# A two-layer decoder with 32 experts: rows gathered in quarters and turned by VectorE, gathers issued six positions ahead, and experts in interleaved order

**Profile.** How to read it: one execution, slowest core, us unless ns; L and a number is a source line. 1 busy time by engine, 2 the same in 40 slices (tenths; PEclk the granted TensorE clock), 3 DMA queues, 4 the chain that set the end, 5 groups by cost and what they waited for, 6 DMA issues and landing times. The chain is left out here.

```text
span 1271.7 us, 17296 instructions
## 1 busy us (share of the span) xinstructions
PE 1036.7 (82%) x5929; PEld 703.9 (55%) x5930; DVE 451.3 (35%) x916; ACT 292.4 (23%) x483; POOL 241.7 (19%) x435
## 2 busy tenths in 40 slices
PE   2889989886896798977899299999966899888970
PEld 1789867764454454544575177775544445444640
DVE  3742366525336222222211624431362222222114
ACT  3313346553100111111111632210001111111111
POOL 2120220302000233323222200000001323322222
PEclk9999989888898799999999699999977999999995
DMA  8022302341205499999985713326063999999925
GB/s 219 2 66 90 98 13 67 133 184 81 99 33 232 149 402 403 400 398 390 407 327 157 240 50 99 107 100 273 34 231 132 391 398 400 401 405 403 352 77 198
DMA packets 101389, 274.77 MB, mean 216 GB/s; under 512 B 18571, under 2 KB 57611, under 8 KB 84941
## 3 DMA queue, kind: packets, MB, share of 16 engines
q1 hardware_dynamic: 87804, 252.19, 52.7%
q0 software_dynamic: 9856, 16.94, 3.9%
q10 hardware_dynamic: 3664, 4.76, 1.1%
HBM read 263.75 MB, written 25.03 MB: 227 GB/s over the span
## 5 line engine op out<-in xcount | busy, mean ns | idle before, releaser
L686 PE MATMUL ps<-ring,work 128*64 128x256 f32 (+1 forms) x1984 | 257.7, 388 | 43.2 <-DMA ring<-in_moe_w_down 32.3
L686 PEld LDWEIGHTS ps<-ring,work 128*64 128x64 f32 (+1 forms) x1984 | 166.6, 145 | 117.8 <-issue 56.3
L813 PE MATMUL ps<-hT_r,ring_r 128*128 128x512 f32 x512 | 168.0, 405 | 4.3 <-DVE work_r L1348 2.4
L1486 DVE TENSOR_TENSOR work<-work,ps 128x256 f32<-128x256 f32 x64 | 27.0, 421 | 306.7 <-ACT work L1072 306.7
L703 PE MATMUL ps<-ring,work 128*64 128x512 f32 (+1 forms) x496 | 132.3, 606 | 0.7 <-issue 0.2
L813 PE MATMUL ps<-ring_r,hT_r 128*128 128x256 f32 x640 | 118.5, 287 | 3.9 <-DVE ring_r L1354 3.6
L813 PEld LDWEIGHTS ps<-hT_r,ring_r 128*128 128x128 f32 x512 | 99.1, 194 | 29.9 <-issue 4.8
L1077 ACT ACTIVATE work<-ps 128x1024 f32<-128x1024 f32 x64 | 65.6, 1024 | 197.6 <-PE ps L703 194.8
L1950 POOL DMA_INDIRECT pair_rows<-work,half_now x57 | 58.1, 1020 | 251.2 <-issue 251.2
L813 PEld LDWEIGHTS ps<-ring_r,hT_r 128*128 128x128 f32 x640 | 100.9, 194 | 4.5 <-issue 4.3
L672 PE MATMUL ps<-ident,work 128*128 128x128 f32 x512 | 75.7, 293 | 32.4 <-DMA work<-xn_rows,tok_now 26.3
(11 more groups left out here) (250 smaller groups left out, 1179.3 us busy)
## 6 DMA issues: line engine op xcount, KB each, us to landing
ring<-in_moe_w_gate SPq DMA_DIRECT2D x62, 1024.0 KB, 13.3
ring<-in_moe_w_up SPq DMA_DIRECT2D x62, 1024.0 KB, 15.7
ring<-in_moe_w_down SPq DMA_DIRECT2D x62, 1024.0 KB, 15.3
ring<-in_ab_w_in SPq DMA_DIRECT2D x14, 1024.0 KB, 7.9
ring<-in_c_w_in SPq DMA_DIRECT2D x24, 512.0 KB, 6.3
work<-pair_rows SPq DMA_DIRECT2D x8, 1024.0 KB, 8.0
x_sb<-in_x SPq DMA_DIRECT2D x8, 512.0 KB, 5.0
ring<-in_ab_w_out SPq DMA_DIRECT2D x2, 2048.0 KB, 10.1
```

Of the source, the lines that this page charges most:

```text
L686: mm = pe.matmul(o.rearrange("s (g f) -> s g f", g=2), xt[:, k, 0:SMALL if small else CAP], rhs, start=(k == 0), stop=(k == KT - 1))
L813: mm = pe.matmul(out, a, b, start=(k == 0 and n == 0), stop=(k == KT - 1 and n == 2))
L1486: dve.tensor_tensor(hid_v.rearrange("p (f c) -> p f c", f=FT), sil_v.rearrange("p (f c) -> p f c", f=FT), ps[:, bank, :].rearrange("p (f g ...
```

**Old kernel.**

| | before |
|---|---|
| median of 3 runs | 1276.69 us (1274.01 to 1277.22) |
| profiled execution | 1273.53 us, span 1271.7 us |
| mean granted TensorE clock | 0.931 of full |
| PE, DVE, ACT, POOL busy | 82%, 35%, 23%, 19% of the span |
| first experts stage: first gather to `fence` | 416.22 to 704.8 us |
| second experts stage: ends with `fence` | 1240.3 us |
| gathers, scatters in all | 64, 64 (57 of these in half rows) |

**Reference program.**

```python
def hier_moe(x, w_rg, b_rg, w_re, b_re, w_gate, w_up, w_down):
    B, S, D = x.shape                                   # 1, 512, 1024
    xt = x.reshape(B * S, D)
    g_prob = jax.nn.softmax((xt @ w_rg + b_rg), axis=-1)            # 4 groups
    g_val, g_idx = lax.top_k(g_prob, 1)
    e_logits = (xt @ w_re + b_re).reshape(-1, N_GROUPS, EXPERTS_PER_GROUP)   # 8 in a group
    e_sel = jnp.take_along_axis(e_logits, g_idx[:, :, None], axis=1)[:, 0]
    e_val, e_idx = lax.top_k(e_sel, 2)
    e_w = jax.nn.softmax(e_val, axis=-1)
    within = jnp.sum(jax.nn.one_hot(e_idx, EXPERTS_PER_GROUP) * e_w[..., None], axis=1)
    gates = (g_val * jax.nn.one_hot(g_idx[:, 0], N_GROUPS))[:, :, None] * within[:, None, :]
    y = jnp.zeros_like(xt)
    for g in range(N_GROUPS):
        hg = jax.nn.silu(jnp.einsum('td,edf->tef', xt, w_gate[g])) * jnp.einsum('td,edf->tef', xt, w_up[g])
        y = y + jnp.einsum('tef,efd->td', hg * gates[:, g, :, None], w_down[g])     # FF is 256
    return y.reshape(B, S, D)
```

**Patch.**

1. Order: position p = 4 i + b of the loop is expert i + 8 b in place of expert p, for weights, gathers, products and scatters.
2. Gather: `xn_rows` is seen as 2048 rows of a quarter (256 numbers, 1 KB). Four indirect DMAs an expert, each for 32 slots: partition 32 q + s gets quarter q of the token in slot s. They are issued for all 128 slots whatever the expert's count, without the branches and the load of the count. Indices out of bounds, those of empty slots, move nothing.
3. Turn: VectorE turns these rows in 32x32 blocks from SBUF to SBUF, then multiplies the gain in, in place. TensorE's eight transposes an expert are gone. VectorE turns two positions ahead.
4. Pool issues the gathers of positions 4 and 5 ahead of the loop, and in the loop those of p+6 ahead of the scatter of p.
5. Routing: the placing products run tile by tile, with one-hots of 4 x 128 columns for the pieces.

```diff
+BLK = 32
+SETS = CAP // BLK
+PIECE = D // SETS
...
+AHEAD = 2
...
+        def expert_at(i, b):
+            return i + b * EG
...
+            def place_tile(layer, t):
+                pe.wait_ge(slot_hot_ready, 4 * layer + t + 1)
+                for k in range(2):
+                    for j in range(SETS):
+                        mm = pe.matmul(ps[:, 4, j * 2 * NE:(j + 1) * 2 * NE], at_piece[t % 2][:, k, j, :],
+                                       id_hot[:, t, k, 0:2, :].rearrange("p i e -> p (i e)"),
+                                       start=t == 0 and k == 0 and j == 0,
+                                       stop=t == TT - 1 and k == 1 and j == SETS - 1)
+                mm.then_inc(pieces_done, 1)
+                pe.wait_ge(half_hot_ready, 4 * layer + t + 1)
+                for col, hot_at in ((HALF_COL, at_half), (PAIR_COL, at_slot)):
                     for k in range(2):
-                        mm = pe.matmul(ps[:, bank, 0:2 * NE], hot_at[:, t, k, :],
-                                       id_hot[:, t, k, :, :].rearrange("p i e -> p (i e)"),
-                                       start=(t == 0 and k == 0), stop=(t == TT - 1 and k == 1))
-                mm.then_inc(slots_done, 1)
+                        mm = pe.matmul(ps[:, 6, col:col + 2 * NE].rearrange("p (i e) -> p i e", i=2),
+                                       hot_at[:, t, k, :], id_hot[:, t, k, 0:2 + k:1 + k, :],
+                                       start=t == 0 and k == 0 and col == HALF_COL,
+                                       stop=t == TT - 1 and k == 1 and col == PAIR_COL)
+                if t == TT - 1:
+                    mm.then_inc(slots_done, 1)
...
+                place_tile(layer, 0)
                 rank_tile(layer, TT - 2)
+                place_tile(layer, 1)
+                place_tile(layer, 2)
                 rank_tile(layer, TT - 1)
-                pe.wait_ge(x_ready, 8 * layer + TT)
-                place_ids(at_slot, 4, (slot_hot_ready, 4 * (layer + 1)))
                 count_experts()
-                place_ids(at_half, 5, (half_hot_ready, 4 * (layer + 1)))
+                place_tile(layer, 3)
...
-                def turn(i, b):
-                    g = base + i * RING + b
-                    pe.wait_ge(xg_loaded[b], rows_before + 16 * i + 16)
-                    if not (isinstance(g, int) and g == 0):
-                        pe.wait_ge(xgT_ready, g)
-                    transpose_rows(xg[:, b, :], gT_done)
...
+                if t >= 2:
+                    dve.wait_ge(pieces_done, 4 * layer + t - 1)
                 for k in range(2):
-                    ins = dve.tensor_scalar(at_slot[:, t, k, :], iota_slot[:, :], rank[:, t, k:k + 1], None,
-                                            ALU.is_equal)
+                    ins = dve.tensor_scalar(at_piece[t % 2][:, k].rearrange("p j s -> p (j s)"), iota_piece[:, :],
+                                            rank[:, t, k:k + 1], None, ALU.is_equal)
...
+                dve.wait_ge(pieces_done, 4 * layer + TT)
+                placed = ps[:, 4, 0:SETS * 2 * NE].rearrange("p (j i e) -> p j i e", j=SETS, i=2)
+                link(dve.tensor_scalar(piece_f[:, :, :], placed[:, :, 1, :], float(SETS), quarter_of[:, 0:1],
+                                       ALU.mult, ALU.add))
+                dve.scalar_tensor_tensor(out=slot_piece[:, :, :], in0=placed[:, :, 0, :], scalar=float(SETS),
+                                         in1=piece_f[:, :, :], op0=ALU.mult, op1=ALU.add).then_inc(slots_ready, 1)
...
+                def turn_rows(i, b, early):
                     g = base + i * RING + b
-                    dve.wait_ge(gT_done, g + 1)
+                    rows = xg[:, b, :].rearrange("p (j c k) -> p j k c", j=SETS, k=KT)
+                    columns = xgT[:, b % 2].rearrange("p k (j s) -> p j k s", j=SETS)
+                    dve.wait_ge(xg_loaded[b], rows_before + 64 * i + 64)
                     if not (early and layer == 0):
                         dve.wait_ge(gu_done, g - 1)
-                    gathered_gain(layer, xgT[:, b % 2], xgT_ready)
+                    dve.transpose(columns, rows).then_inc(xg_turned, 1)
+                    dve.wait_ge(xg_turned, g + 1)
+                    dve.tensor_tensor(xgT[:, b % 2], xgT[:, b % 2],
+                                      g_ffn[:, layer, :].unsqueeze(2).to_broadcast([P, KT, P]),
+                                      ALU.mult).then_inc(xgT_ready, 1)
...
-                gain_of(0, 0, True)
+                for b in range(2):
+                    turn_rows(0, b, True)
                 def body(i, first, last):
                     for b in range(RING):
                         hidden_of(i, b, first)
-                        if b < RING - 1:
-                            gain_of(i, b + 1, first and b == 0)
+                        hidden_T_of(i, b, first)
+                        if b + 2 < RING:
+                            turn_rows(i, b + 2, False)
                         elif not last:
-                            gain_of(i + 1, 0, False)
-                        hidden_T_of(i, b, first)
+                            turn_rows(i + 1, b + 2 - RING, False)
...
+            def gather_set(layer, b, j):
+                pool.indirect_dma_start(
+                    out=xg[:, b, j * PIECE:(j + 1) * PIECE], out_offset=None,
+                    in_=xn_dram[layer].rearrange("r (n c) -> (r n) c", n=SETS),
+                    in_offset=bass.IndirectOffsetOnAxis(ap=piece_now[:, b, j:j + 1], axis=0),
+                    bounds_check=last_piece, oob_is_err=False).then_inc(xg_loaded[b], 16)
...
-                def gather_step(e, b):
-                    pool.tensor_copy(tok_now[:, b:b + 1], slot_tok[:, layer, bass.ds(e, 1)]).then_inc(tok_copied, 1)
-                    pool.wait_ge(tok_copied, base + e + 1)
+                def gather_step(i, b):
+                    e = expert_at(i, b)
+                    pool.tensor_copy(piece_now[:, b, :], slot_piece[:, :, bass.ds(e, 1)].rearrange(
+                        "p j o -> p (j o)")).then_inc(tok_copied, 1)
+                    pool.wait_ge(tok_copied, base + i * RING + b + 1)
                     pool.sem_inc(indirect_turn, 1)
-                    count = tokens_of(layer, e)
-                    with pool.If(count > SMALL):
-                        gather(layer, tok_now[:, b:b + 1], xg[:, b, :], xg_loaded[b])
+                    for j in range(SETS):
+                        gather_set(layer, b, j)
+                for b in range(XB):
+                    gather_step(0, b)
+                pool.wait_ge(pairs_ready, layer + 1)
+                def gather_ahead(i, b):
+                    pool.wait_ge(xg_turned, base + i * RING + b - XB + 1)
+                    gather_step(i, b)
+                for b in range(AHEAD):
+                    gather_ahead(1, b)
+                def scatter_step(i, b):
+                    e = expert_at(i, b)
+                    g = base + i * RING + b
+                    pool.tensor_copy(half_now[:, b:b + 1], slot_half[:, bass.ds(e, 1)])
+                    pool.tensor_copy(pair_now[:, b:b + 1], slot_pair[:, bass.ds(e, 1)]).then_inc(
+                        pair_copied, 1)
+                    pool.wait_ge(y_ready, g + 1)
+                    pool.wait_ge(pair_copied, g + 1)
+                    pool.sem_inc(indirect_turn, 1)
+                    with pool.If(tokens_of(layer, e) > SMALL):
+                        scatter(layer, pair_now[:, b:b + 1], y_sb[:, b % 2, :], y_stored[b % 2])
                     with pool.Else():
-                        with pool.If(count > TINY):
-                            gather(layer, tok_now[0:SMALL, b:b + 1], xg[0:SMALL, b, :], xg_loaded[b])
-                        with pool.Else():
-                            gather(layer, tok_now[0:TINY, b:b + 1], xg[0:TINY, b, :], xg_loaded[b])
-                for b in range(XB):
-                    gather_step(b, b)
-                pool.wait_ge(halves_ready, layer + 1)
-                def body(i, first, last):
+                        scatter_halves(layer, half_now[:, b:b + 1], y_sb[:, b % 2, 0:512], y_stored[b % 2])
+                def body(i, rounds_left):
                     for b in range(RING):
-                        e = i * RING + b
-                        pool.tensor_copy(half_now[:, b:b + 1], slot_half[:, layer, bass.ds(e, 1)])
-                        pool.tensor_copy(pair_now[:, b:b + 1], slot_pair[:, layer, bass.ds(e, 1)]).then_inc(
-                            pair_copied, 1)
-                        pool.wait_ge(y_ready, base + e + 1)
-                        pool.wait_ge(pair_copied, base + e + 1)
-                        pool.sem_inc(indirect_turn, 1)
-                        with pool.If(tokens_of(layer, e) > SMALL):
-                            scatter(layer, pair_now[:, b:b + 1], y_sb[:, b % 2, :], y_stored[b % 2])
-                        with pool.Else():
```

(124 more changed lines are left out.)

1 line of the change is left out of this document (removed).

**Predicted.** Weight loads were taken to bound the experts stage, TensorE its end; gains of 17 and 10 us less 8 made 19, taken as 18 for Pool's load, so 1259 us, 8 times in 10 between 1243 and 1288.

**After the run.** Run time went up by 3.0%.

The kernel after the change takes 1315.35 us (median of 4 runs, 1311.66 to 1317.74) against 1276.8 us before (4 runs): a ratio of 1.0304, with a 95% interval of 1.0273 to 1.0335. It is slower, by 38.5 us.

A forecast was written before the change was run, and what follows sets the result against it.

The forecast's parts named there:

- The step that failed: Experts stage, Pool: five issues in place of two, with copies, branch and register load, about 8.2 us an expert against 8.5 for loads.
- The head of a stage: Start of each stage: four gather issues in place of one and wider routing one-hots, about 2 us a layer before first weight slot frees.
- The sum: Both layers' gains less the costs: 17 + 10 - 8 = 19 us, taken as 18 since Pool's load eats some.
- The interleaved order: Near each stage's end: large experts every fourth, so TensorE keeps up; expert 30 starts about 14 us earlier, second layer 8 us.
- 1 KB pieces: Gathers, DMA engines: rows in pieces of 1 KB may cost 2 us a layer.
- The rival of the prediction: Both stages: 0.3 us more around each issue makes Pool the bound, about 9.5 us an expert, 1295 us; slower overall given 0.18.

**Why the prediction was wrong.**

The prediction was 1259 us, faster; the kernel takes 1315.35 us, 3.0% slower. The main cause is Pool: it issues four gathers and a scatter for every expert one after the other, and that takes longer than the expert's weights take to load. With two of the four gather issues of every expert left out (slots 64 to 127 are then not gathered), and turns and multiplies as they are, the kernel took 1244.4 us, 71 us less, with the DMA share back at 1.02.

- **The step that failed: Pool was put at about 8.2 us an expert against 8.5 us for the loads, so that the loads would stay the bound.** Both numbers were off, and their order is what decides. An undisturbed round of Pool takes 8.81 us: 5.97 for a copy and four gathers (1.00 to 1.05 us each, with gaps of 0.79 and three of 0.30), 2.84 for the scatter. Five issues of 0.99 us make 4.95 of the forecast 8.2 and leave 3.25 us for all that is around them; measured, this is 3.7 us. Disturbed rounds bring the mean to 9.41 us in the first stage and 9.44 in the second. The loads ran at 8.04 us with two gather issues less. Each stage lost about 1.1 us at each position against the 8.33 of before, 27 us over 25 positions of the first.
- **A term was missing: VectorE's gain multiply now reads two SBUF operands, and delays Pool.** A gather that meets it took up to 2.07 us in place of 1.00. With the turn written to PSUM, so that the multiply read one operand there, the mean gather fell from 1107 to 1012 ns, 24.2 us over 256, and the kernel took 1288.89 us, 26.5 us less. The turn itself, 2.03 us, did no such harm. The Trainium skill says in "GPSIMD Engine Reference", section Specifications, that GpSimd's SBUF interfaces are shared with VectorE and contend with its instructions "in a 2-port perf mode or with two SBUF inputs". The trace agrees: a gather took 1.00 us beside the multiply that reads PSUM, and 2.02 us beside the one with two SBUF inputs.
- **The head of a stage was put at about 2 us; for Pool it was 21.5.** The first products start 3 us later in the first stage (425.94 against 423.00 us), about as forecast. But Pool issues the gathers of six positions, at 5.9 to 7.4 us each, and of one more, ahead of the first scatter: it comes at 461.91 us and not at 440.39. ScalarE's copies wait for the two result buffers meanwhile. The sum had only counted the first gather. The late first scatter is not by itself what costs the time, since what is gathered early need not be gathered at the end: with the scatter put first and gathers four ahead, the first scatter came at 441.87 us, the last six positions took 49.7 us in place of 26.1, and the kernel took 1351.91 us. There VectorE waited 254.4 us for rows, 23.8 after the change.
- **The interleaved order was put at about 14 us in the first layer and 8 in the second; it was worth 12 to 17 us in all, and only with gathers far ahead.** Put back to the order of number, the changed kernel took 1332.29 us, 17 us more, and the one with two gather issues less 12.3 us more. The last six positions of the first stage took 26.1 us where they had taken 52.0 before the change, and 37.0 with the order put back, so the order is only a part of this. The order alone, on the kernel before, took 1280.76 us against 1275.78 for the kernel before beside it, a ratio of 1.0037: with a gather issued 5 us before its turn TensorE waited 51.3 us for rows in place of 26.3 and could not catch up between large experts.
- **1 KB pieces were put at 2 us a layer for the DMA engines, and were of little weight.** The packets that Pool issues took 51 us of the 16 engines' time in place of 50, and the weights' packets 671 in place of 670: about 2 us in both layers together. What they could cost beyond that was not tested alone.
- **The rival of the prediction was the right one, at too low a price.** It gave 9.5 us an expert for Pool and 1295 us. The pace came out at 9.41 us, near its 9.5 partly by luck: the undisturbed round was 8.81 us, and of the other 0.60 us, 0.38 went when the multiply read one operand from PSUM (9.03 us). It did not speak of the multiply or of the late head of each stage.

TensorE's clock was granted at 0.887 in place of 0.931 of full over the span, and the gate and up products took 437 ns in place of 388 in the mean. This did not set the time: the kernel with two issues less had 0.907 and 417 ns, both worse than the kernel before, and was the fastest of all.

**What to carry to other kernels.**

When work moves to an engine that was 19% busy, add up one full round of that engine in the new form, every issue with the gap before it, and compare it with the round of what bounds the stage: here 9.4 against 8.0 us, which Pool's busy share of 36% of the span doesn't tell. Halve the count of issues as an experiment before tuning around them: here two issues less at 1.3 us each gave 71 us. Look at what else such an experiment takes away: this one also removed packets from the DMA engines, and the shares of the queues had to show that this was of no weight. When data is prefetched by an engine that also drains results, vary the lead as well: an order of work that should even out the load gave nothing here while the gathers came only just in time, and 12 to 17 us with gathers six positions ahead.

**What the runs showed of the hardware.**

- Where VectorE runs no multiply with two SBUF operands, an indirect gather costs Pool about 1.0 us whatever it moves: 0.95 us for one gather of at most 64 whole rows before the change, 1.00 us for each set of 32 slots in quarters, also those whose slots are all empty. Between back-to-back issues 0.30 us pass, after a copy of the indices 0.79 us; with a register load and a branch it is 1.5 to 1.8 us.
- A 32x32 turn of 128x1024 float32 takes VectorE 2.03 us from SBUF to SBUF and 2.04 us to PSUM; its source steps by eight elements in both. It delays no gather: one issued at 423.18 us, while VectorE turned from 422.09 for 2.01 us, took 1.00 us. The multiply with two SBUF operands does, as told above. The Trainium skill describes in "SBUF — State Buffer", section "SBUF: two separate sides", a pair of ports that VectorE and GpSimd share and that one of them holds for a whole instruction. The gather at 579.13 us, which ends 0.87 us after the multiply of 579.05 to 580.28, fits a gather that stood still until the multiply ended.
- After 3.5 us without a product TensorE's granted clock was 0.66 of full over the next 5 us, and eight down products took 3.11 us in place of 1.94.
